# One step of a two-layer hybrid decoder: where the cache pages are asked for, the order of the RWKV solve and of the attention pairs, and eight unread products

### What is the reference?

```
for layer l in (0, 1):
    cols = rmsnorm(x) @ w_in[l]
    h_ml = head_norm(mlstm_chunkwise(...), ml_norm_w) * sigmoid(ml_o)

    # RWKV, a recurrence over time for each of 4 heads of width 64
    S = S * w_t - (S @ kk_t) (a_t * kk_t)^T + v_t k_t^T
    out_t = S @ r_t
    h_rw = (head_norm(out, rw_ln_w) + rw_ln_b + bonus) * g

    # compression network: 32 cached rows to one key and one value
    hid = silu(blocks(pages + new rows) @ cmp_w1)
    ck, cv = hid @ cmp_w2

    # attention of 8 heads: compressed, selected and window keys
    o = g0 * softmax(q ck^T) cv + g1 * softmax(q_rot ks^T) vs + g2 * softmax(q_rot kw^T) vw
    x = x + concat(h_ml, h_rw, o) @ w_out[l]
    x = x + (swiglu(...) if l == 0 else moe(...))
```

### What was edited?

RWKV: 8 of the 20 later pages are asked for once one tile is out, 12 once two are. `rw_y`, `rw_x`, `rw_u` and the state come at earlier levels, and the hidden products are cut at other places. RWKV's head norm is done for the first three tiles (12 of 20 groups) ahead of the last solve and for the rest behind it; its scale and its bonus are multiplied by the gate ahead of time (`rw_gate_dve`). The products for the sample states and their additions move behind the head norm's transposes, in other banks.

Attention: the pairs start at once; the compressed keys' scores, softmax and transposes are spread over pairs 8 to 28. A one-element exponential goes ahead of the pairs. Five products of the identity with a table, 128x512 each and read by nothing, stand at the end of the compression network, and three more in the samples' attention ahead of its first transposes.

```diff
 # rw_pe: order on TensorE
             rw_level_y_pe(two_, 6, 2)
+            rw_y_pe(0)
             rw_level_d_pe(two_, 6, 2)
-            rw_y_pe(0)
+            rw_x_pe(1)
             rw_level_y_pe(two_, 6, 3)
             rw_level_d_pe(two_, 6, 3)
-            rw_x_pe(1)
+            rw_u_pe(1)
             rw_level_y_pe(two_, 6, 4)
+            rw_y_pe(1)
             rw_level_d_pe(two_, 6, 4)
-            rw_u_pe(1)
...
             rw_u_pe(2)
-            hidden_values_wait_pe()
-            hidden_part_pe(1, 0, 0, 2)
             rw_turn_pe(4, 0)
             rw_y_pe(2)
+            hidden_values_wait_pe()
+            hidden_part_pe(1, 0, 0, 3)
+            rw_x_pe(3)
             rw_level_y_pe((4,), 12, 1)
...
         def hidden_values_pe():
-            rw_add_pe()
             pe.wait_ge(S("rw_tile"), len(TILES))
             pe.wait_ge(S("rw_state"), len(TILES))
             hidden_part_pe(1, 1, 0, 16)
             pe.wait_ge(S("rw_cw1_in"), 32)
             hn_pe(1)
+            rw_add_pe()
             hn_pe(0)
 # rw_act
+                if k == 4:
+                    out(1)
                 if k == 5:
                     hn_act(a, 0)
-                    out(1)
 # rw_dve
                 rw_level_grows_dve(v, one, 0, k)
+                if k in (1, 2):
+                    rw_gate_dve(v, k - 1)
...
             rw_x_dve(v, 4)
+            ve.wait_ge(S("rw_tile"), 3)
+            head_norm_step(v, 1, 1, 0, 12)
+            head_norm_step(v, 1, 2, 0, 12)
+            rw_u_dve(v, 4)
+            head_norm_step(v, 1, 3, 0, 12)
+            head_norm_step(v, 1, 4, 0, 12)
+            ve.wait_ge(S("rw_tile"), len(TILES))
+            for k in range(1, 5):
+                head_norm_step(v, 1, k, 12, 20)
+            ve.wait_ge(S("rw_hid"), 1)
+            hidden_sum_dve(v, 2)
+            head_norm_step(v, 1, 6)
             rw_tokens_dve(v, vmask, TK[0:64, 4, 512:768], "rw_vmask")
-            rw_u_dve(v, 4)
             rw_tokens_dve(v, umask, XU[0:64, 1, :], "rw_umask")
-            head_norm_step(v, 0, 6)
-            rw_samples_dve(v)
+        def rw_gate_dve(v, j):
+            v(ve.scalar_tensor_tensor(rcumx[:, j, :], rcumx[:, j, :], V("lnb", j), rg[:, j, :], ALU.add, ALU.mult))
+            v(ve.tensor_scalar(rg[:, j, :], rg[:, j, :], V("lnw", j), None, ALU.mult))
 # hn_dve, RWKV
-                        v(ve.tensor_scalar(o, b, V("lnw", j), V("lnb", j), ALU.mult, ALU.add))
+                        v(ve.tensor_tensor(o, b, rg[:, j, a0:b0], ALU.mult))
                         v(ve.tensor_tensor(o, o, rcumx[:, j, a0:b0], ALU.add))
-                        v(ve.tensor_tensor(o, o, rg[:, j, a0:b0], ALU.mult))
 # cmp_pe, at its end
             last.then_inc(S("cmp_kv"), 1)
+            for k in range(5):
+                pe.matmul(bank(7), ident, tb("cos")[:, 0:512], start=True, stop=True)
 # at_pe (c_scores: two heads of one query tile at a time, 64 products in 8 parts)
-        C_TURN = 10
+        C_SCORES, C_MASK, C_EXP, C_NORM, C_TURN, C_COPY = 8, 16, 20, 22, 27, 28
             for s_ in range(len(PAIRS)):
                 pair_scores(s_)
+                if C_SCORES <= s_ < C_SCORES + 8:
+                    c_scores(s_ - C_SCORES)
 # at_act
-            ac.wait_ge(S("at_c_max"), 1)
-            a(ac.activation(Pc, Pc, ACT.Exp), S("at_c_exp"))
+            a(ac.activation(unused[:, 0:1], ident[:, 0:1], ACT.Exp))
             for s_ in range(len(PAIRS)):
                 total(s_)
+                if s_ == C_EXP:
+                    ac.wait_ge(S("at_c_max"), 1)
+                    a(ac.activation(Pc, Pc, ACT.Exp), S("at_c_exp"))
 # at_dve: mask, maximum, subtraction and norm of the compressed keys move between top(16) and top(25)
 # sa_pe
             scores(0)
+            for _ in range(3):
+                pe.matmul(bank(4), ident, tb("cos")[:, 0:SEQ], start=True, stop=True)
             pe.wait_ge(S("sa_c_p"), 1)
 # main, DVE
                     rw_dve(v)
-                    eng.wait_ge(S("rw_hid"), 1)
-                    hidden_sum_dve(v, 2)
                     hn_dve(v, 1)
+                    rw_samples_dve(v)
 # main, sync (EARLY_B = 3 samples of 4 pages)
+                    eng.wait_ge(S("rw_tile"), 1)
+                    load_pages(eng, l, range(EARLY_B, 5))
                     eng.wait_ge(S("rw_tile"), 2)
-                    load_pages(eng, l, range(EARLY_B, NB))
+                    load_pages(eng, l, range(5, NB))
```

More of the change, by code:

```diff
@@ L1411, in rw_pe @@
             rw_level_y_pe(two_, 6, 2)
+            rw_y_pe(0)
             rw_level_d_pe(two_, 6, 2)
-            rw_y_pe(0)
+            rw_x_pe(1)
             rw_level_y_pe(two_, 6, 3)
             rw_level_d_pe(two_, 6, 3)
-            rw_x_pe(1)
+            rw_u_pe(1)
             rw_level_y_pe(two_, 6, 4)
+            rw_y_pe(1)
             rw_level_d_pe(two_, 6, 4)
-            rw_u_pe(1)
             rw_level_y_pe(two_, 6, 5)
             rw_level_d_pe(two_, 6, 5)
-            rw_y_pe(1)
             rw_level_y_pe(two_, 6, 6)
@@ L1429, in rw_pe @@
             rw_u_pe(2)
-            hidden_values_wait_pe()
-            hidden_part_pe(1, 0, 0, 2)
             rw_turn_pe(4, 0)
             rw_y_pe(2)
+            hidden_values_wait_pe()
+            hidden_part_pe(1, 0, 0, 3)
+            rw_x_pe(3)
             rw_level_y_pe((4,), 12, 1)
-            hidden_part_pe(1, 0, 2, 4)
-            rw_x_pe(3)
+            rw_u_pe(3)
             rw_level_d_pe((4,), 12, 1)
-            hidden_part_pe(1, 0, 4, 7)
-            rw_u_pe(3)
+            hidden_part_pe(1, 0, 3, 6)
+            rw_y_pe(3)
             rw_level_y_pe((4,), 12, 2)
-            hidden_part_pe(1, 0, 7, 10)
-            rw_y_pe(3)
+            hidden_part_pe(1, 0, 6, 9)
             rw_level_d_pe((4,), 12, 2)
-            hidden_part_pe(1, 0, 10, 13)
             rw_x_pe(4)
-            hidden_part_pe(1, 0, 13, 16)
+            hidden_part_pe(1, 0, 9, 12)
             rw_u_pe(4)
+            hidden_part_pe(1, 0, 12, 16)
             rw_y_pe(4)
@@ L1587, in rw_add_pe @@
                             t = slice(32 * r_, 32 * r_ + 32)
-                            last = pe.matmul(ps_buf[64 * f:64 * f + 64, 2 * j + r_, 0:256], TK[t, 4, at + c:at + c + 64],
-                                             rows[t, j, :, 64 * f:64 * f + 64], start=at > 0, stop=at == 0)
+                            last = pe.matmul(ps_buf[64 * f:64 * f + 64, 4 + r_, 256 * j:256 * j + 256],
+                                             TK[t, 4, at + c:at + c + 64], rows[t, j, :, 64 * f:64 * f + 64],
+                                             start=at > 0 and j == 0, stop=at == 0 and j == 1)
             last.then_inc(S("rw_add"), 1)
@@ L1642, in rw_dve @@
                 rw_level_grows_dve(v, one, 0, k)
+                if k in (1, 2):
+                    rw_gate_dve(v, k - 1)
             for k in range(1, 7):
                 rw_level_keeps_dve(v, two_, 6, k)
-                if k == 1:
-                    rw_x_dve(v, 0)
-                    rw_ckb_zero_dve(v)
[L1648 to L1660, removed]
+                if k in (1, 3):
+                    rw_x_dve(v, k // 2)
+                if k in (2, 4):
+                    rw_state_dve(v, k // 2 - 1)
+                rw_level_grows_dve(v, two_, 6, k)
+                if k in (1, 3):
+                    rw_u_dve(v, k // 2)
+                if k < 5:
+                    head_norm_step(v, 0, k)
+                if k == 5:
+                    rw_ckb_zero_dve(v)
             rw_x_dve(v, 2)
@@ L1664, in rw_dve @@
             rw_second_dve(v, 4)
+            rw_state_dve(v, 2)
+            rw_x_dve(v, 3)
+            rw_level_keeps_dve(v, (4,), 12, 1)
+            rw_u_dve(v, 3)
+            rw_level_grows_dve(v, (4,), 12, 1)
             rw_spread_dve(v, kmask, 0, "rw_kmask")
-            rw_state_dve(v, 2)
-            rw_level_keeps_dve(v, (4,), 12, 1)
-            rw_x_dve(v, 3)
             rw_spread_dve(v, rmask, 1, "rw_rmask")
-            rw_level_grows_dve(v, (4,), 12, 1)
-            rw_u_dve(v, 3)
+            rw_state_dve(v, 3)
             rw_level_keeps_dve(v, (4,), 12, 2)
-            rw_state_dve(v, 3)
+            head_norm_step(v, 0, 6)
             rw_level_grows_dve(v, (4,), 12, 2)
             rw_x_dve(v, 4)
+            ve.wait_ge(S("rw_tile"), 3)
[10 more added lines that the diff above has]
+            head_norm_step(v, 1, 6)
             rw_tokens_dve(v, vmask, TK[0:64, 4, 512:768], "rw_vmask")
-            rw_u_dve(v, 4)
             rw_tokens_dve(v, umask, XU[0:64, 1, :], "rw_umask")
-            head_norm_step(v, 0, 6)
-            rw_samples_dve(v)
+        def rw_gate_dve(v, j):
+            ve = nc.vector
+            v(ve.scalar_tensor_tensor(rcumx[:, j, :], rcumx[:, j, :], V("lnb", j), rg[:, j, :], ALU.add, ALU.mult))
+            v(ve.tensor_scalar(rg[:, j, :], rg[:, j, :], V("lnw", j), None, ALU.mult))
         def rw_lev(k, n):
@@ L1763, in rw_samples_dve @@
             ve = nc.vector
```

(72 more changed lines are left out.)

### What did one profiled run look like?

How to read it: one execution, slowest core, us unless ns; L and a number is a source line. 1 busy time by engine, 2 the same in 40 slices (tenths; PEclk the granted TensorE clock), 3 DMA queues, 4 the chain that set the end, 5 groups by cost and what they waited for, 6 DMA issues and landing times.

```text
span 2653.7 us, 39804 instructions
## 1 busy us (share of the span) xinstructions
PE 2388.7 (90%) x15754; PEld 2042.9 (77%) x15754; DVE 1709.5 (64%) x2014; ACT 1121.7 (42%) x1332; POOL 408.8 (15%) x194
## 2 busy tenths in 40 slices
PE   7998976898999999999997779894999999999993
PEld 7997954346999999999887543493888888888882
DVE  7886646425543244488664751435989899898995
ACT  4232302733322122233321144324777777777772
POOL 2332000002334344233300100021000000000001
PEclk9999986887999999999997879696999999999996
DMA  4213124102223443222141240016999999999993
GB/s 173 77 57 114 43 72 164 54 17 64 73 85 102 134 142 104 86 86 70 34 137 56 72 150 15 23 51 261 418 400 390 387 373 388 383 381 386 371 361 115
DMA packets 117307, 455.63 MB, mean 172 GB/s; under 512 B 13122, under 2 KB 47810, under 8 KB 87682
## 3 DMA queue, kind: packets, MB, share of 16 engines
q1 hardware_dynamic: 112194, 435.27, 45.1%
q0 software_dynamic: 2624, 9.44, 1.0%
q10 hardware_dynamic: 2304, 8.39, 0.8%
HBM read 414.81 MB, written 42.95 MB: 172 GB/s over the span
## 4 chain that ended last, share of the span: by engine, by line
PE 79%; DVE 11%; ACT 4%; issue 2%; DMA 2%; SPq 1%; POOL 1%; DVEq 0%; ACTq 0%; POOLq 0%
PE ps_buf L509 29%; PE ps_buf L2690 12%; PE ps_buf L2694 6%; PE ps_buf L2721 6%; PE ps_buf L2727 3%; ACT arena L2051 2%; PE ps_buf L1967 2%; PE ps_buf L1344 2%; PE ps_buf L1360 2%; PE ps_buf L1356 2%; PE ps_buf L2001 2%; PE ps_buf L1468 1%; PE ps_buf L2154 1%; DVE cols_buf L741 1%; PE ps_buf L1460 1%
## 5 line engine op out<-in xcount | busy, mean ns | idle before, releaser
L2812 DVE TENSOR_TENSOR ring_lo<-ring,high_buf 128x2048 fp32r<-128x2048 f32 (+2 forms) x288 | 594.4, 2108 | 51.2 <-ACT high_buf L2768 47.8
L509 PE MATMUL ps_buf<-xh_buf,whl_buf 128*128 128x288 f32 x3392 | 600.9, 297 | 26.1 <-DMA tab<-d_tab 13.2
L2768 ACT CAST high_buf<-ring 128x2048 fp32r<-128x2048 f32 (+2 forms) x288 | 503.6, 1766 | 126.5 <-PE ps_buf L2694 68.2
L509 PEld LDWEIGHTS ps_buf<-xh_buf,whl_buf 128*128 128x128 f32 x3392 | 502.0, 190 | 33.0 <-issue 25.2
L497 POOL TENSOR_TENSOR whl_buf<-arena,whl_buf 128x1024 fp32r<-128x1024 f32 (+1 forms) x114 | 299.7, 2629 | 511.1 <-ACTq L158 510.9
L509 PE MATMUL ps_buf<-xl_buf,whl_buf 128*128 128x288 f32 x1696 | 364.6, 296 | 0.0
L494 ACT CAST whl_buf<-arena 128x1024 fp32r<-128x1024 f32 (+1 forms) x114 | 124.9, 1096 | 516.1 <-PE ps_buf L509 498.4
L2690 PE MATMUL ps_buf<-high_buf,xbh_buf 128*128 128x512 f32 (+1 forms) x768 | 290.8, 379 | 5.3 <-ACT high_buf L2768 5.3
L2690 PE MATMUL ps_buf<-high_buf,xbl_buf 128*128 128x512 f32 (+1 forms) x768 | 288.5, 376 | 0.0
L509 PEld LDWEIGHTS ps_buf<-xl_buf,whl_buf 128*128 128x128 f32 x1696 | 274.1, 190 | 0.0
L2694 PE MATMUL ps_buf<-ring_lo,xbh_buf 128*128 128x512 f32 (+1 forms) x768 | 195.7, 377 | 0.0
(11 more groups left out here) (557 smaller groups left out, 3490.5 us busy)
## 6 DMA issues: line engine op xcount, KB each, us to landing
ring<-d_moe_up SPq DMA_DIRECT2D x128, 1024.0 KB, 7.6
ring<-d_moe_dn SPq DMA_DIRECT2D x80, 1024.0 KB, 7.3
ring<-d_moe_up SPq DMA_DIRECT2D x64, 768.0 KB, 6.4
arena<-d_w_in SPq DMA_DIRECT2D x54, 512.0 KB, 3.6
arena<-d_w SPq DMA_DIRECT2D x44, 512.0 KB, 4.0
arena<-d_w SPq DMA_DIRECT2D x16, 704.0 KB, 4.1
arena<-d_pages_c SPq DMA_DIRECT2D x64, 128.0 KB, 2.1
cols_buf<-d_w_out SPq DMA_DIRECT2D x16, 512.0 KB, 3.6
```

Of the source, the lines that this page charges most:

```text
L509: last = nc.tensor.matmul(ps_buf[0:rows, b + a_, 0:HALF], w, m[:, a_ * HALF:(a_ + 1) * HALF], start=start, stop=stop)
L2768: ac.copy(high_part(n), ring[:, 2048 * slot:2048 * slot + unit_cols(n % BLOCK_UNITS)])\
L2812: ve.tensor_tensor(low_part(n), ring[:, at:at + unit_cols(n % BLOCK_UNITS)], high_part(n).bitcast(F32), ALU.subtract).then_inc(S("moe_lo"), 1)
```

### How long did it take before?

| | us |
|---|---|
| time, median of 3 runs | 2654.87 (2651.67 to 2658.96) |
| profiled execution: own time, span | 2655.52, 2653.7 |
| TensorE busy, VectorE busy, ScalarE busy (share of the span) | 2388.7 (90%), 1709.5 (64%), 1121.7 (42%) |
| mean granted clock of TensorE, of full speed | 0.923 |
| layer 1: TensorE's wait for RWKV's head norm and sample states, then for RWKV's output | 7.5, 5.3 |
| layer 0: the same two waits | 7.2, 5.3 |
| layer 0: TensorE's wait for the last cache page | 13.0 |

### What did the forecast say?

The prediction took TensorE's waits for other engines and its lower clock as the bound; 15 + 3 - 2 + 13 + 4 = 33 us a layer, 66 for two, gave 2589 us, range 2565 to 2617.

### Did it help?

The edit saved 2.3% of the run time.

The changed kernel took 2594.32 us (median; 2590.18 to 2596.36) where the kernel before took 2653.6 us in the same comparison. The ratio is 0.9771, with a 95% interval of 0.9752 to 0.9791: faster by 59 us. The profiled execution took 2590.18 us, its span is 2588.3 us for 2653.7 us before.

A forecast was written before the change was run, and what follows sets the result against it.

The forecast's parts named there:

- Pages and solve: RWKV: earlier page requests remove the 11.7 us wait and half-speed work, 15 us a layer; gate products and tighter solve cost 2.
- RWKV's tail: End of RWKV: less head norm behind the last solve, sample states off the path, their store still limiting: 3 us a layer.
- Attention pairs: Prompt's attention: with pairs first ScalarE becomes the limit, the stage falls from 65 to about 52 us: 13 us a layer.
- Unread products: Waits ahead of attention and in samples' attention: five and three products fit; a kept-up clock gives 4 us, half of 8.

### Why the prediction came out right, and which steps of it did not

The forecast was 2589 us, 66 us less, by 33 us for each of two layers; the measured time was 2594.32 us, 59 us less. That the sum held is in part luck: two terms were too small and one far too large.

**Pages and solve: forecast 15 us a layer for the pages, less 2 for the gate products and the new order of the solve; measured 19 to 20.** The step named the right cause: TensorE waited 11.7 us for the last cache page, and ran at the lower clock around it. That both are gone is the main cause of the measured gain. In layer 1 RWKV's solve took 144.3 us before and 124.3 us after; for the same products TensorE was idle for 15.4 us of it before and for 3.1 after, and busy for 128.9 us at a mean clock of 0.89 before and for 121.2 us at 0.98 after. Two things in this step failed: the size (its own terms, 11.7 and 5 us, add up to 16.7), and which edit brings the gain. Asking for the pages sooner in the otherwise old kernel gave 7.4 us in layer 1, 8.2 in layer 0, and 2636.5 us in all (ratio 0.9946): the idle time fell to 8.4 us, but the busy time stayed at 128.5, so the wait shrank and the clock hardly came back (0.91). The order of the solve, booked as a cost, gave the other 12.6 us in layer 1 on top, 5.3 of idle time and 7.3 of clock. With it the last page is asked for 95.6 us after RWKV's first product (110.7 before, 101.6 with sooner pages alone), and TensorE comes to the product that needs it at 100.6 us (101.3 and 99.7). TensorE's wait for VectorE at the end of the solve, after which the clock fell, shrank from 1.9 to 0.8 us. That the clock falls ahead of the wait for pages, and not because of it, is what the prediction didn't see; it priced half-speed work only behind that wait. That the wait for VectorE is what brings the clock down is likely from the order in time, but not shown.

**RWKV's tail: forecast 3 us from less head norm behind the last solve, measured 2 in the traces, and none of it from the edits that were meant.** With the head norm, the sample states and the transposes in their old order the kernel took 2589.75 us, no more than the changed one, and the tail 28.0 us for 30.8 before. What shows of a gain there is the gate products', booked as a cost: TensorE's wait for RWKV's output fell from 5.3 to 2.9 us with them and the old order. What the head norm in parts saves on VectorE is waited for at the store of the sample states: 7.9 us ahead of the compression network, for 2.2 before. The prediction named that store as the limit and still let some gain through.

**Attention pairs: forecast 13 us a layer, measured 2.** This step failed. It took ScalarE as the limit once the pairs of heads go ahead of the compressed keys' work. In fact TensorE fell to 1.2 GHz 4 us into the stage and became the limit: 2.34 us a pair, where ScalarE needs 1.3 to 1.5. The compressed keys' work had only moved from ahead of the pairs to between them. With the old order put back the kernel took 2593.5 us, the same. With one unread product of 256 columns behind each of the first eight pairs, the clock stayed at 1.00 from there to the end of the compressed keys' products, the stage went from 62.8 to 54.7 us and the kernel to 2579.7 us: the clock is what took the forecast gain. That extra run got 8 of the missing 11 us a layer.

The Trainium skill ("TensorE: Matmul & The Clock Gate", "Part 1: The HAM clock gate") says that a monitor sets the engine's clock by how busy it has been recently. The kept-busy pairs agree with that, 1.00 for 0.50; yet in the changed kernel TensorE's rows show it busy for 10.00 of 10 us in two windows running, at 0.50 in both, so a full busy row alone didn't bring the clock back there.

**Unread products: forecast 4 us a layer, half of the 8 that a clock kept up would give; the samples' attention got shorter by 7.5 in the changed kernel's profile.** The three products there fill a wait of 3.0 us, and the mean clock behind them rose from 0.50 to 0.80. Without them the median was 2604 us, but single runs lay between 2588 and 2615 us. In the profiles of five kernels with them this stretch took 31.5 us on average (27.8 to 34.5), of three kernels without them 37.2 (32.9 to 38.5): some 6 us a layer, more than forecast, though the clock is not up every time. The five at the end of the compression network took 4.56 us and fit into their wait of 4.6 us as forecast, and are worth little: the kernel took 2597.0 us without them, ratio 0.9805 to the kernel before where the changed kernel has 0.9771, and the compression network and the pairs together took 93.3 us for 92.4 in layer 1. The high clock that they hand on is lost in the next stage after 4 us.

Some 4 us more, in layer 1's mLSTM, are a difference of the two profiled executions with no edit near it: in the run with the products behind the first eight pairs it took 37.0 us, as long as before.

### What carries over to other kernels?

A wait of TensorE can cost twice, by its length and by work around it that runs at half the clock. Here they came apart: sooner pages took 7.0 us off the idle time and 0.5 off the busy time. So look where the clock falls first, since that can be behind a small wait ahead of the large one (here 1.9 us for VectorE, some 6 us ahead of the wait for pages). Before an engine is named as the new limit of a stage, cost the others at the lower clock as well: the attention pairs ran there after TensorE had idled some 0.4 us ahead of each of three pairs (6.82 us busy of 8.00). Unread products paid here where they bridged a wait ahead of a stretch that TensorE itself limits (the samples' attention) or stood in the gaps of the pairs, and hardly where the stage behind them had gaps of its own.

### What was not expected of the hardware?

TensorE was busy without a gap by its rows and stayed at the lower clock: 34.00 of 34.00 us at 0.50 in the samples' attention before, 20.00 of 20.00 us at 0.50 in the changed kernel's attention pairs, and 23.00 of 23.00 us there with the five unread products left out. Eight unread products of 256 columns, one behind each of the first eight pairs of the changed kernel, kept the clock at 1.00 there.

The compressed keys' products, of only 32 columns each, followed the clock nearly in full: 7.07 us for all 32 of them at 0.50 and 3.79 us at 1.00.
